# Feed-forward stage 2 in seven block products, with the attention tiles sent out to memory around it

## The diff under test

ffn2 gets the same plan as the other feed-forward stages: three plain pairs, then 19 pairs by seven products. Its tiles for h, gates, w_next, the sums and the full x sums lie where those of the other three stages do, over the places of the attention tiles. So `kc_*` and `vc_*` get outputs of their own and leave by DMA, `k_T` and `v_tok` have left already, and all of them and the cosine table are loaded once the last product of ffn2's second half is done. The split of x for ffn2 (`xh_2`, `xl_2`) is formed during the compression, two tiles an item in items 3 to 6. The places of the pages overlap `xh_k`, the prompt parts and k and v tiles otherwise than before, so the loads of pages for batch 1 and on wait until the prompt parts are copied and the four row outputs have been sent. Item 6 is woven into ffn2's first pair of blocks.

```diff
-PLAIN = {"ffn0": (3, 0), "ffn1": (3, 0), "ffn2": (FH, FH), "ffn3": (3, 0)}
+PLAIN = {"ffn0": (3, 0), "ffn1": (3, 0), "ffn2": (3, 0), "ffn3": (3, 0)}
...
+        with ExitStack() as s:
+            th_2, tl_2 = sb(s, "t_high_2", [P, 3, NQ, HALF], F32R), sb(s, "t_low_2", [P, 3, NQ, HALF], F32R)
+            xh_2, xl_2 = sb(s, "xh_2", [P, KT, NT], F32R), sb(s, "xl_2", [P, KT, NT], F32R)
...
-            with ExitStack() as s:
-                xh_f, xl_f = sb(s, "xh_f", [P, KT, NT], F32R), sb(s, "xl_f", [P, KT, NT], F32R)
-                hh_f, hl_f = sb(s, "hh_f", [P, FH, NT], F32R), sb(s, "hl_f", [P, FH, NT], F32R)
-                sg_f = sb(s, "silu_gate_f", [P, NT])
-                hf_f = sb(s, "h_full_f", [P, NT])
             with ExitStack() as s:
                 with ExitStack() as s2:
-                    xh_k = sb(s2, "xh_k", [P, KT, NT], F32R)
-                    xl_k = sb(s2, "xl_k", [P, KT, NT], F32R)
+                    sb(s2, "below_prompt_parts", [P, 2 * KT * NT - 2 * G * 256 - 2 * 256])
+                    xp = sb(s2, "cmp_prompt", [P, 2, G, 8, 32])
+                    p1 = sb(s2, "cmp_next", [DH, 2, 256])
+                xh_k = sb(s, "xh_k", [P, KT, NT], F32R)
+                xl_k = sb(s, "xl_k", [P, KT, NT], F32R)
                 with ExitStack() as s2:
                     pg1 = sb(s2, "cmp_pages_1", [P, NPG, 512])
-                    xp = sb(s2, "cmp_prompt", [P, 2, G, 8, 32])
-                    p1 = sb(s2, "cmp_next", [DH, 2, 256])
...
-            return ((xh_s, xl_s, hh_s, hl_s, sg_s, hf_s) if (s, 0) in RUNS else
-                    (xh_f, xl_f, hh_f, hl_f, sg_f, hf_f))
+            return (*((xh_2, xl_2) if s == "ffn2" else (xh_s, xl_s)), hh_s, hl_s, sg_s, hf_s)
...
-        def split_x(p):
+        def split_x(run, p):
 
             if p in (5, 6, 7):
-                return th[:, p - 5], tl[:, p - 5]
+                t_hi, t_lo = (th_2, tl_2) if run.s == "ffn2" else (th, tl)
+                return t_hi[:, p - 5], t_lo[:, p - 5]
             ks, ts = {1: (K1, T1), 2: (K2, T1), 3: (K2, T2), 4: (K1, T2)}[p]
-            return xh_s[:, ks, ts], xl_s[:, ks, ts]
+            hi, lo = ffn_tiles(run.s)[0:2]
+            return hi[:, ks, ts], lo[:, ks, ts]
...
-            elif m == KEPT:
-                s = STAGES[m]
-                act.wait_ge(w_used, U0[s])
-                act.wait_ge(free[0], F0[s])
-                act.wait_ge(free[1], F1[s])
-                act.wait_ge(hq_out, I_Q)
-                for k in range(KT):
-                    high(act, xh, g0, k)
...
-        def first_pair_pe(pe, u, uses, hi, lo, m):
-
-
-            if m in SQUARED:
+        def first_pair_pe(pe, u, uses, hi, lo, m, between=None):
+
+
+            if m:
                 for slot in range(2):
                     take_block(pe, u + slot, slot, uses[slot])
                     for k in range(KT):
-                        if slot == 0 and k == 5:
+                        if slot == 0 and k == 5 and m != KEPT:
                             mean_pe(pe, m)
+                        if between:
+                            between(slot, k)
                         if slot == 0:
                             pe.wait_ge(xn_ready, 8 * m + k + 1)
...
-            pe.wait_ge(root_ready, n + 1)
+            if n is None:
+                pe.wait_ge(hq_out, I_Q)
+            else:
+                pe.wait_ge(root_ready, n + 1)
...
-            if not plain and m in SQUARED:
+            if m in SQUARED:
                 weighted(0, 3)
+            if m == KEPT:
+                act.wait_ge(hq_out, I_Q)
...
+                        if m == KEPT:
+                            act.wait_ge(kv_sent, 16 * 8)
                         sum_high(act, run, 7)
                         sum_high(act, run, 5)
...
+                        if m == KEPT:
+                            dve.wait_ge(kv_sent, 16 * 8)
                         sum_low(dve, run, 7)
...
-                    if e == e0:
+                    if e == e0 < N_CMP - 1:
                         item_sums_pe(pe, j, 6, form)
-                    if e == e0 + 1 or e == e0 == N_CMP - 1:
+                    if e == e0 + 1:
                         item_spread_pe(pe, j, 7, 7, form)
-                    if e == e0 + 2 or e == e0 == N_CMP - 1:
+                    if e == e0 + 2:
                         item_rot_pe(pe, j, 7, 7, parts_k, form)
-            pe.wait_ge(vc_taken, N_CMP)
+
+        def last_item_pe(pe):
+
+            def between(slot, k):
+                if (slot, k) == (0, 3):
+                    item_sums_pe(pe, 6, 6, BY_SAMPLE)
+                if (slot, k) == (0, 7):
+                    item_spread_pe(pe, 6, 7, 7, BY_SAMPLE)
+                if (slot, k) == (1, 0):
+                    pe.wait_ge(ck_ready, N_CMP)
+                    pe.wait_ge(vc_taken, N_CMP)
+                if (slot, k) == (1, 3):
+                    item_rot_pe(pe, 6, 7, 7, parts_k, BY_SAMPLE)
+            return between
 
         def raw_past(j):
...
+                if e == 3:
+                    act.wait_ge(kv_sent, 16 * 4)
+                if 3 <= e < 7:
+                    for k in range(2 * e - 6, 2 * e - 4):
+                        high(act, xh_2, G_FFN + 16, k)
...
+                if 3 <= e < 7:
+                    for k in range(2 * e - 6, 2 * e - 4):
+                        low(dve, KEPT, xh_2, xl_2, G_FFN + 16, k)
...
+            pool.wait_ge(xp_ready, 8)
+            pool.wait_ge(kv_sent, 16 * 4)
             batch(1, 1)
             batch(2, 0, 2)
             batch(3, 1, 6)
             with pool.Fori(2, SB // 2) as bp:
                 for s in range(2):
                     batch(2 * bp + s, s, 4 * bp + 2 * s)
-
+            pool.wait_ge(vc_taken, N_CMP)
+            for t, name in ((vc_p, "vc_p"), (vc_s, "vc_s")):
+                pool.dma_start(o[name], t[:]).then_inc(kv_sent, 16)
+            pool.wait_ge(hq_out, I_Q)
+            for t, name in ((kc_p, "kc_p"), (kc_s, "kc_s")):
+                pool.dma_start(o[name], t[:]).then_inc(kv_sent, 16)
+
+        def kept_back_pool(pool):
+
+            run = RUNS["ffn2", 1]
+            pool.wait_ge(p_used, 7 * (run.first + run.n))
+            pool.wait_ge(kv_sent, 16 * 8)
+            pool.dma_start(atab[:], a["atab"]).then_inc(kv_tabs, 16)
+            for to, back in ((k_t[:], o["kv_fm"][:, 4:8, :]), (v_tok[:, 0:4, :], o["kv_tok"][:, 0:4, :]),
+                             (v_tok[0:ST, 4, :], o["kv_tok"][0:ST, 4, :]), (kc_p[:], o["kc_p"]),
+                             (kc_s[:], o["kc_s"]), (vc_p[:], o["vc_p"]), (vc_s[:], o["vc_s"])):
+                pool.dma_start(to, back).then_inc(att_in, 16)
 
         def kv_sp(sp):
...
             sp.wait_ge(phase, 4 * KV_BARRIER)
+            sp.wait_ge(xp_ready, 8)
+            sp.wait_ge(kv_sent, 16 * 4)
             batch(1, 1)
...
+            dve.wait_ge(kv_tabs, 16 * 6)
...
+            pool.wait_ge(att_in, 16 * 8)
...
-            pe.wait_ge(att_in, 16)
+            pe.wait_ge(att_in, 16 * 8)
...
+                            if NORMS[s] == KEPT:
+                                sp.wait_ge(hq_out, I_Q)
                             sp.wait_ge(xh_ready, 8 * NORMS[s] + 8)
...
+                    kept_back_pool(pool)
```

More of the change, by code:

```diff
@@ L56 @@
 SCALE = DH ** -0.5
-KV_SHARED = max(2 * KT * NT, NPG * 512 + 2 * G * 256 + 2 * 256 + 4 * 4 * NC_S + 2 * (SB + 1) * NC_S)
 UA = KT * P
@@ L253, in trunk_program @@
             k_t = sb(kvp, "k_T", [P, 4, NT])
+            kc_p = sb(kvp, "kc_prompt_T", [P, 2, NC_P])
+            kc_s = sb(kvp, "kc_sample_T", [P, SB, 2, NC_S])
+            vc_p = sb(kvp, "vc_prompt", [NC_P, 256])
+            vc_s = sb(kvp, "vc_sample", [NC_S, SB, 256])
+            ctab = sb(kvp, "cmp_cos_sin", [P, 2, NC_S])
             v_tok = sb(kvp, "v_tok", [P, 5, 512])
[L255 to L258, removed]
             atab = sb(kvp, "att_cos_sin", [P, 2, NT])
-            ctab = sb(kvp, "cmp_cos_sin", [P, 2, NC_S])
-            with ExitStack() as s:
-                xh_f, xl_f = sb(s, "xh_f", [P, KT, NT], F32R), sb(s, "xl_f", [P, KT, NT], F32R)
-                hh_f, hl_f = sb(s, "hh_f", [P, FH, NT], F32R), sb(s, "hl_f", [P, FH, NT], F32R)
-                sg_f = sb(s, "silu_gate_f", [P, NT])
-                hf_f = sb(s, "h_full_f", [P, NT])
             with ExitStack() as s:
                 with ExitStack() as s2:
-                    xh_k = sb(s2, "xh_k", [P, KT, NT], F32R)
-                    xl_k = sb(s2, "xl_k", [P, KT, NT], F32R)
+                    sb(s2, "below_prompt_parts", [P, 2 * KT * NT - 2 * G * 256 - 2 * 256])
[3 more added lines that the diff above has]
+                xl_k = sb(s, "xl_k", [P, KT, NT], F32R)
                 with ExitStack() as s2:
                     pg1 = sb(s2, "cmp_pages_1", [P, NPG, 512])
-                    xp = sb(s2, "cmp_prompt", [P, 2, G, 8, 32])
-                    p1 = sb(s2, "cmp_next", [DH, 2, 256])
[L274 to L277, removed]
                 kraw = sb(s, "kv_raw", [P, 8, NT])
```

(21 more changed lines are left out.)

## What the kernel has to compute

```python
def swiglu(xn, w_in, w_out):
    a, b = jnp.split(xn @ w_in, 2, axis=-1)
    return (jax.nn.silu(a) * b) @ w_out

def compress_blocks(tok, w1, b1, w2, pe):      # blocks of 32 tokens, stride 16
    ...
    h = b1 + pe.reshape(-1) @ w1
    for j in range(r):
        h = h + chunks[:, j:j + nc] @ w1r[j]
    return jax.nn.gelu(h) @ w2

def trunk(x, pos, ret_s0, past_rows, past_win, w):
    ...
    for layer in range(DEPTH):                 # DEPTH = 2
        if layer == N_A_LAYERS:                # 1
            rows, win = shared_kv_rows(x, kv_norm, kv_w, k_norm, pos)
            ...
            ctx = build_context(all_rows, k_norm, cmp_w1, cmp_b1, cmp_w2, cmp_pe)
        x = x + 0.5 * swiglu(rmsnorm(x, ffn_norm[layer, 0]), ffn_w_in[layer, 0], ffn_w_out[layer, 0])
        if layer < N_A_LAYERS:
            mix, s = retention(rmsnorm(x, ret_norm[layer]), ...)
        else:
            mix = nsa_mixer(rmsnorm(x, nsa_norm[j]), nsa_w_in[j], q_norm[j], nsa_w_out[j], pos, ctx, ...)
        x = x + mix
        x = x + 0.5 * swiglu(rmsnorm(x, ffn_norm[layer, 1]), ffn_w_in[layer, 1], ffn_w_out[layer, 1])
```

## Baseline

| what | value |
|---|---|
| median of 3 runs | 2913.97 us (2913.48 to 2914.88) |
| the profiled execution's own time | 2920.56 us |
| span of the profiled execution | 2918.9 us, mean granted TensorE clock 0.975 |
| TensorE (PE) busy | 2754.1 us, 94% |
| VectorE / ScalarE / GpSimd busy | 57% / 34% / 7% |
| PE on the chain that ended last | 84% |
| kv stage | about 1414 to 1600 us from the start |
| ffn2 | from there to about 2038 us |

### Profiler output for the unedited kernel

One profiled execution on the slowest core, in us unless ns is written; L12 is line 12 of the kernel. 1 busy time (PEld: TensorE's weight loads), 2 busy tenths in 40 slices (PEclk: granted clock), 3 DMA queues, 4 the chain that ended last, 5 costly groups with the idle time before them and its releaser, 6 DMA issues.

```text
span 2918.9 us, 51689 instructions
## 1 busy us (share of the span) xinstructions
PE 2754.1 (94%) x20531; PEld 2534.9 (87%) x20531; DVE 1662.4 (57%) x2687; ACT 991.2 (34%) x1715; POOL 206.4 (7%) x298
## 2 busy tenths in 40 slices
PE   7999999999999799999999999999978866999999
PEld 7999998787887699999977999999955545999999
DVE  7848753545453687585522433345568843685783
ACT  5525432121212354253213221223235522452451
POOL 0000012212121000000001000000010023000000
PEclk9999999999999899999989999999979988999999
DMA  3222232424242322222335222232140045222222
GB/s 123 84 99 93 88 116 73 167 73 166 73 166 73 123 95 86 92 92 86 118 112 190 65 84 81 80 95 80 59 159 1 2 145 178 97 86 97 79 87 91
DMA packets 83176, 288.32 MB, mean 99 GB/s; under 512 B 10465, under 2 KB 18721, under 8 KB 82353
## 3 DMA queue, kind: packets, MB, share of 16 engines
q1 hardware_dynamic: 64224, 212.37, 22.6%
q0 software_dynamic: 18768, 73.42, 7.2%
HBM read 260.97 MB, written 33.16 MB: 101 GB/s over the span
## 4 chain that ended last, share of the span: by engine, by line
PE 84%; DVE 7%; issue 3%; DMA 2%; ACT 2%; POOL 1%; POOLq 1%; ACTq 0%; DVEq 0%
PE ps L576 47%; PE ps L697 7%; PE ps L699 7%; PE ps L701 7%; PE ps L1182 4%; DVE att_stats L2269 1%; PE ps L1803 1%; PE ps L1779 1%; DVE probs L2281 1%; PE ps L2171 1%; PE ps L1233 1%; DMA sample_state<-in_state 1%; DVE probs_T L2291 1%; DMA out_state_s<-sample_state 1%; DVE w_low L448 1%
## 5 line engine op out<-in xcount | busy, mean ns | idle before, releaser
L448 DVE TENSOR_TENSOR w_low<-w_staged,w_high 128x1024 fp32r<-128x1024 f32 (+1 forms) x220 | 303.8, 1381 | 410.2 <-ACT w_high L443 400.1
L443 ACT ACTIVATE w_high<-w_staged 128x1024 fp32r<-128x1024 f32 (+1 forms) x220 | 252.7, 1149 | 825.0 <-PE ps L576 687.3
L697 PE MATMUL ps<-xh_s,w_high 128*128 128x288 f32 x912 | 270.1, 296 | 1.9 <-issue 1.9
L699 PE MATMUL ps<-xl_s,w_high 128*128 128x288 f32 x912 | 269.3, 295 | 0.0
L701 PE MATMUL ps<-xh_s,w_low 128*128 128x288 f32 x912 | 268.5, 294 | 0.0
L576 PE MATMUL ps<-hh_s,w_high 128*128 128x288 f32 x1056 | 223.8, 293 | 4.2 <-DVE w_low L448 4.2
L576 PE MATMUL ps<-hl_s,w_high 128*128 128x288 f32 x1056 | 226.6, 295 | 0.0
L576 PE MATMUL ps<-hh_s,w_low 128*128 128x288 f32 x1056 | 224.7, 293 | 0.0
L697 PE MATMUL ps<-t_high,w_high 128*128 128x288 f32 x684 | 201.6, 295 | 0.5 <-DVE w_low L861 0.5
L699 PE MATMUL ps<-t_low,w_high 128*128 128x288 f32 x684 | 201.9, 295 | 0.0
L701 PE MATMUL ps<-t_high,w_low 128*128 128x288 f32 x684 | 201.4, 295 | 0.0
(11 more groups left out here) (442 smaller groups left out, 6373.8 us busy)
## 6 DMA issues: line engine op xcount, KB each, us to landing
w_staged<-in_wa SPq DMA_DIRECT2D x210, 512.0 KB, 3.6
w_staged<-in_wb SPq DMA_DIRECT2D x64, 704.0 KB, 4.0
w_next_pair<-in_wa SPq DMA_DIRECT2D x60, 512.0 KB, 3.7
sample_state<-in_state POOLq DMA_DIRECT2D x32, 512.0 KB, 7.2
out_state_s<-sample_state POOLq DMA_DIRECT2D x32, 512.0 KB, 4.6
cmp_pages<-in_pages_cmp POOLq DMA_DIRECT2D x36, 256.0 KB, 4.8
cmp_pages<-in_pages_cmp SPq DMA_DIRECT2D x28, 256.0 KB, 4.9
k_pages<-in_pages_k SPq DMA_DIRECT2D x32, 128.0 KB, 3.4
```

Of the source, the lines that this page charges most:

```text
L443: act.activation(wh[:, slot, 0:size], wf[:, slot, 0:size], ACT.Copy).then_inc(hi_ready, 1)
L448: dve.tensor_tensor(wl[:, slot, 0:size], wf[:, slot, 0:size], wh[:, slot, 0:size].bitcast(F32), ALU.subtract).then_inc(lo_ready, 1)
L697: pe.matmul(ps[:, product_bank(p, j), 0:HALF], w_hi[:, cols], x_hi[:, k, :], start=(p in (1, 7, 2) and k == 0), stop=False, skip_group_che ...
L699: pe.matmul(ps[:, product_bank(p, j), 0:HALF], w_hi[:, cols], x_lo[:, k, :], start=False, stop=False, skip_group_check=True)
```

## Forecast, written ahead of the run

The prediction took TensorE to bound the kernel where the change acts. From 2914 us it took 36 us off for ffn2 and added 9 us for the compression: 2887 us, between 2877 and 2899.

## On the chip

Faster: a run takes 1.2% less time than it did.

| kernel | median us | range us (runs) | ratio to before, 95% interval |
|---|---|---|---|
| before | 2914.43 | 2913.48 to 2918.37 (4) | |
| changed | 2880.65 | 2875.13 to 2885.47 (4) | 0.9882 [0.9864, 0.9899] |

What follows compares the result with a forecast made beforehand.

Steps and rivals of the forecast that it cites:

- ffn2 becomes like its twin: ffn2: built like ffn1 (395.4 us), it takes about 402 us instead of 438.3, a gain of 36 us.
- Not all of 228 x 0.133 = 30.4 us arrives: ffn2: 19 of 22 pairs drop from 96 to 84 matmuls, worth 30.4 us; ffn1's span includes weight sums and joins.
- The idle start at low clock goes away: Start of ffn2: 24 us with little work at clock 0.73, because x is split only then; early splitting avoids this.
- The delayed pages: Compression, batch 1: page loads wait for row outputs and land near 1541, 7 us later; 9 us with a clock dip.
- The splitting during the compression costs nothing: Compression: extra splitting falls on ScalarE and VectorE, busy 30 and 22 of 84 us, and costs nothing.
- The reload costs nothing: End of ffn2: loading tiles back has some 70 us of output blocks and query products to land in; no cost.
- The case that the forecast set against itself: Compression and ffn2: batches shift 15 us or more, first products stall 25 us; about 2922 us; slower given 0.02.

## Looking back

### Why the prediction was right

The forecast was 2887 us in a range of 2877 to 2899, faster; measured were 2880.65 us, and 2884.39 and 2882.07 us in two further sets of runs. The main cause of the gain is the 228 matmuls less in ffn2: with all 22 pairs made plainly again, and the new layout, the reload and the early split kept, the kernel took 2910.93 us, 26.5 us more than the changed kernel on the same chip (2884.39), of the 30.6 us that the change brings there.

- **ffn2 becomes like its twin: right, with terms of the sum that were off and nearly cancel.** The forecast took the span of ffn1, which was already built this way, 395.4 us, less 1.3 for the mean, plus 4.5 for item 6's matmuls and 3 for a start that waits: about 402 us. Measured from the first matmul of its first pair (1601.00) to the mean of nsa's norm (1930.32 + 74.04 = 2004.36), the stage takes 403.4 us. Item 6's matmuls took only about 2.5 us, in three pieces of 0.8 to 0.9 at full clock, and the wait was 2.7. But the 395.4 us of ffn1 start behind the first 30 matmuls of its first pair, which run from 1011.78 us on, while ffn2's span holds its own 30: 4.0 us that the sum did not have. With them 395.4 - 1.3 + 2.5 + 2.7 + 4.0 = 403.3. The forecast gain was 36 us. Over the stretch it was reckoned for (438.3 us before) it is 34.9; a further 3.1 come from the time between the last page batch and that stretch (5.8 us before, 2.7 after), where TensorE had waited for item 6's norm: 38.0 in all.
- **Not all of 228 x 0.133 = 30.4 us arrives: right, through the twin.** 26.5 us do. TensorE is idle for 4.7 us in the stage of products (2.7 in the second pair, 0.6 among the products, 0.7 at each of the two joints to the output blocks) and for 3.2 us in the plain one; the other 2.4 of the missing 3.9 us are not placed. A sum from the matmul count alone would have missed this; the twin's span held the joints.
- **The idle start at low clock goes away: right.** The stretch after the compression stood at a granted clock of 0.73 over 24 us, and is now at 1.00. TensorE was busy for 19 of these 24 us, so the old start was slow more than idle. With x split late and item 6 ahead of the first pair, the clock was 0.64 and 0.78 there, and the kernel took 2888.95 us, 4.6 us more (6.1 us in the traces). With all pairs plain, the new start made the stage 10.8 us shorter than in the kernel before (434.3 against 445.1 us), though the profiled execution of the kernel before was itself 6.1 us above its median. This is the second part of the gain; its size is known only as some 5 to 11 us.
- **The delayed pages: right in kind, too dear.** The forecast had the four row outputs land near 1532, from 216 GB/s, the mean of the stretch, and batch 1 start near 1541: 7 us and 2 us of clock, 9 in all. The pages were issued at 1526.99 and batch 1 started at 1536.42, so the compression grew by 5.4 us, not 9 (by 5.1 and 1.8 in two further profiles of the same kernel): 3.3 us of it is the later batch 1 (18.23 instead of 14.96 us behind the first page matmul) and 2.8 its matmuls at a lower clock (9.99 instead of 7.17), with 0.7 won back behind. The step that failed was to take a mean over 84 us for the rate of one burst: the last row output, issued at 1519.48, had landed 6.5 us later, and the pages then took 9.4 us from issue to the start of batch 1, about as forecast. The three that were issued from 1518.43 on are 1152 + 1024 + 128 KB, 2.36 MB in the 8.6 us up to 1526.99, at least 275 GB/s. The Trainium skill, "DMA: Bandwidth & Descriptors", section "Where 436 GB/s comes from", gives 435 GB/s as the ceiling of the 16 ports. The trace agrees to within 2%: in the reload it has 441 GB/s over 3 us (1934 to 1937), a little above the page's figure, and there the measurement decides. Beside the row outputs the best slice has 415.
- **The splitting during the compression costs nothing: right.** Batches follow each other every 8.5 to 9.2 us with it (1547.25, 1556.01, 1564.50, 1573.09, 1581.90, 1591.12), 8.5 to 9.3 before; taking it out changed the compression by 0.6 us.
- **The reload costs nothing: right, by the trace alone.** The loads are issued from 1929.91 to 1933.63 and the last has landed by 1949.8, some 20 us after the first was issued and 50 us ahead of nsa's first matmuls (2000.20); nsa and ffn3 together take 878.5 us instead of 879.9. No run left the reload out.
- **The case that the forecast set against itself did not come.** It had the pages shift the batches by 15 us or more, and the first products stall for 25 us on sums. The compression grew by 5.4 us at most in three profiles, and TensorE waited 3.8 us in all in ffn2 up to its first joint.

The DMA issues of the changed kernel during the reload (what, count, KB each, us from issue to landing):

```profile
w_staged<-in_wb SPq DMA_DIRECT2D x4, 704.0 KB, 7.1
k_T<-out_kv_fm POOLq DMA_DIRECT2D x1, 1152.0 KB, 9.5
v_tok<-out_kv_tok POOLq DMA_DIRECT2D x1, 1024.0 KB, 12.1
...
vc_sample<-out_vc_s POOLq DMA_DIRECT2D x1, 504.0 KB, 16.2
```

Here the weight blocks of the output products take 7.1 us to land beside the reload, 4.1 us over the whole kernel, and TensorE still runs the 558 matmuls of that piece in the same 74.04 us as in the second half of ffn1.

What stays open is how much the wait of the pages is worth in the median: 2.0 us in one set of runs and 9.0 us in another.

### What to carry to other kernels

Where a stage is to be rebuilt as another stage of the same kernel already is, take the twin's whole span from the trace, not the count of matmuls saved: joints and start-ups are in it. But see that both spans begin and end at the same matmul: here one began 30 matmuls into its stage, 4.0 us. When a tile is moved, look at which loads now wait for its old contents to leave; this, and not the reload in a busy stage with some 50 us to spare, was the price. Work formed ahead on engines with spare time pays twice when it closes a gap at the start of a stage, since here TensorE's clock was low behind the gap as well.

### What the runs showed of the hardware that was not expected

The same kernel, in the same place, met the low clock in one execution and not in another. The 32 matmuls of batch 1 took 9.99 us behind a wait of 4.97 us, 8.86 behind 3.64, and 7.17 behind 2.84; in the first the granted clock over the 10 us was 0.69, in the last 1.00. The full clock is 2.4 GHz, the lower level 1.2. For batch 1 the order holds in all eight profiles: 7.14 to 7.17 us behind waits of 0.84 to 2.84, 8.83 to 8.86 behind 3.50 to 3.89, and 9.99 behind 4.97. The length of the wait alone does not say it, though. With the pages loaded early, a wait of only 0.93 us ahead of a later batch was followed by 8.86 us, at a clock of 0.81; with x split late, the same batch ran at full clock behind a wait of 0.91:

```profile
1573.35 7.17 PE L1802 MATMUL ps<-cmp_pages,cmp_w 128*128 128x256 f32 x32 [0.91 <-DMA cmp_pages<-in_pages_cmp]
```

The Trainium skill, "TensorE: Matmul & The Clock Gate", section "What's actually happening", says that 1.2 GHz is the state of an idle array, and that the number of matmuls run at it is "run-variable" for one kernel. The trace agrees, with 7.17 to 9.99 us for the same 32 matmuls. Of the 5.8 us between two profiled spans of the unchanged code (2882.4 and 2876.6 us), 3.3 lie in the compression (79.8 and 76.5 us), so a difference of a few us around such a wait needs more than one profile.
